# Lower halves of the latent attention's weights made by GpSimd, and a split of the latent made four norms later

**Trace summary.** One profiled execution on the slowest core, in us unless ns is written; L12 is line 12 of the kernel. 1 busy time (PEld: TensorE's weight loads), 2 busy tenths in 40 slices (PEclk: granted clock), 3 DMA queues, 4 the chain that ended last, 5 costly groups with the idle time before them and its releaser, 6 DMA issues. The chain is left out here.

```text
span 2703.2 us, 36812 instructions
## 1 busy us (share of the span) xinstructions
PE 2546.5 (94%) x14963; PEld 2153.8 (80%) x14963; DVE 1682.6 (62%) x2725; ACT 990.2 (37%) x1361; POOL 113.4 (4%) x148
## 2 busy tenths in 40 slices
PE   7999988999999999988999999999999888989997
PEld 2888887888888888965668989987778887767786
DVE  4888875457667776544436766746877775354734
ACT  4226544432211222344434322324642223344632
POOL 0110000000000000000000000000610000000000
PEclk9999999999999999999999999999999999999999
DMA  6650002223344333321013444322220001312232
GB/s 239 190 164 31 16 17 78 79 78 90 99 140 133 94 105 104 89 73 45 10 40 109 133 148 133 120 91 71 78 80 9 17 9 40 101 51 67 80 101 85
DMA packets 62107, 232.28 MB, mean 86 GB/s; under 512 B 6898, under 2 KB 9586, under 8 KB 61299
## 3 DMA queue, kind: packets, MB, share of 16 engines
q1 hardware_dynamic: 46962, 175.40, 19.9%
q0 software_dynamic: 14976, 54.53, 6.6%
HBM read 227.02 MB, written 2.10 MB: 85 GB/s over the span
## 5 line engine op out<-in xcount | busy, mean ns | idle before, releaser
L378 DVE TENSOR_TENSOR w_lo<-w_raw,w_hi 128x1024 fp32r<-128x1024 f32 (+4 forms) x284 | 350.2, 1233 | 396.8 <-ACT w_hi L337 391.2
L337 ACT ACTIVATE w_hi<-w_raw 128x1024 fp32r<-128x1024 f32 (+4 forms) x284 | 297.9, 1049 | 267.7 <-PE late_acc L459 93.4
L459 PE MATMUL mid_acc<-mid_h_hi,w_hi 128*128 128x258 f32 x832 | 279.4, 336 | 1.5 <-DVE mid_od_fq L627 1.0
L459 PE MATMUL mid_acc<-mid_h_hi,w_lo 128*128 128x258 f32 x832 | 279.0, 335 | 0.0
L459 PE MATMUL mid_acc<-mid_h_lo,w_hi 128*128 128x258 f32 x832 | 277.1, 333 | 0.0
L459 PE MATMUL late_acc<-late_h_hi,w_hi 128*128 128x258 f32 x704 | 199.3, 283 | 0.0
L459 PE MATMUL late_acc<-late_h_hi,w_lo 128*128 128x258 f32 x704 | 198.4, 282 | 0.0
L459 PE MATMUL late_acc<-late_h_lo,w_hi 128*128 128x258 f32 x704 | 197.6, 281 | 0.0
L459 PEld LDWEIGHTS mid_acc<-mid_h_hi,w_hi 128*128 128x128 f32 x832 | 157.3, 189 | 19.4 <-issue 2.4
L459 PEld LDWEIGHTS mid_acc<-mid_h_lo,w_hi 128*128 128x128 f32 x832 | 157.5, 189 | 18.6 <-issue 1.2
L459 PEld LDWEIGHTS mid_acc<-mid_h_hi,w_lo 128*128 128x128 f32 x832 | 156.8, 188 | 16.1
(11 more groups left out here) (552 smaller groups left out, 6154.1 us busy)
## 6 DMA issues: line engine op xcount, KB each, us to landing
w_raw<-in_up SPq DMA_DIRECT2D x88, 512.0 KB, 3.6
mid_side_raw<-in_ada_t POOLq DMA_DIRECT2D x48, 512.0 KB, 3.9
w_raw<-in_down SPq DMA_DIRECT2D x32, 704.0 KB, 4.0
qvz_side_raw<-in_ada_t POOLq DMA_DIRECT2D x32, 512.0 KB, 4.0
w_raw<-in_dn_qkv SPq DMA_DIRECT2D x25, 512.0 KB, 3.2
late_side_raw<-in_ada_t POOLq DMA_DIRECT2D x24, 512.0 KB, 4.2
w_raw<-in_da SPq DMA_DIRECT2D x18, 512.0 KB, 3.3
w_raw<-in_ev_qvz SPq DMA_DIRECT2D x16, 512.0 KB, 3.8
```

The lines of the kernel that those rows point to most:

```text
L337: nc.scalar.activation(K.whi[:, g % 2, 0:width], K.raw[:, g % 2, 0:width], ACT.Copy).then_inc(K.hi_done, 1)
L378: nc.vector.tensor_tensor(K.wlo[:, g % 2, 0:width], K.raw[:, g % 2, 0:width], K.whi[:, g % 2, 0:width].bitcast(F32), ALU.subtract).then_in ...
L459: last = nc.tensor.matmul(self.acc[i % len(self.acc)][:, at:at + width], left[:, j, cols], right[k][:, moving:moving + width], start=(k == ...
```

**Old kernel.**

| | us |
|---|---|
| time, median of 3 (2702.50 to 2712.41) | 2703.07 |
| the profiled execution's own time | 2705.02 |
| span of its profile | 2703.2 |
| TensorE matmuls busy in the span | 2546.5 (94%) |
| VectorE busy | 1682.6 (62%) |
| ScalarE busy | 990.2 (37%) |
| GpSimd busy | 113.4 (4%) |

**Reference program.**

```python
def mla_project(p, qa_w, w_qb, kva_w, w_kvb, qn_w, kn_w, cos, sin):
    q_lat = rms_norm(p[..., :Q_LORA], qa_w)                       # 384
    kv_lat = rms_norm(p[..., Q_LORA:Q_LORA + KV_LORA], kva_w)     # 256
    k_pe = rms_norm(p[..., Q_LORA + KV_LORA:], kn_w[MLA_NOPE:])   # 64
    q = (q_lat @ w_qb).reshape(bsz, t_len, MLA_HEADS, MLA_QK)     # 6 heads of 192
    kv = (kv_lat @ w_kvb).reshape(bsz, t_len, MLA_HEADS, MLA_NOPE + MLA_V_DIM)
    q_nope = rms_norm(q[..., :MLA_NOPE], qn_w[:MLA_NOPE])
    q_pe = rms_norm(q[..., MLA_NOPE:], qn_w[MLA_NOPE:])
    k_nope = rms_norm(kv[..., :MLA_NOPE], kn_w[:MLA_NOPE])
    ...
```

**Change tried.** A flow can be told to have its weights' lower halves made by GpSimd; the three flows of this block are told so, and the block gets a program for GpSimd. `Norms` takes the number of norms by which the split of a normed result (upper half on ScalarE, lower on VectorE) follows that norm; it was one, and is now four for the one job that has a split, the keys' and values' latent. The last two weight tiles of the block, which a later product reads, go over with `f3`.

```diff
@@ class Flow
+    def pool(self, pool):
+        K, nc = self.K, self.K.nc
+
+        def split(i):
+            if i >= self.n + self.then:
+                return
+            g, width = self.tile(i)
+            pool.wait_ge(K.hi_done, g + 1)
+            for wait in self.matmuls_done(i - 2):
+                pool.wait_ge(*wait)
+            nc.gpsimd.tensor_tensor(K.wlo[:, g % 2, 0:width], K.raw[:, g % 2, 0:width],
+                                    K.whi[:, g % 2, 0:width].bitcast(F32), ALU.subtract).then_inc(K.lo_done, 1)
+        for i in range(self.given, self.n + self.then):
+            split(i)
+
     def dve(self, dve):
         K, nc = self.K, self.K.nc
 
         def split(i):
-            if i >= self.n + self.then:
+            if self.low_on_pool or i >= self.n + self.then:
                 return
...
@@ class Norms, dve
         for j in range(n + 2):
-            if 2 <= j and self.jobs[j - 2][5]:
-                dve.wait_ge(self.hi_done, self.parts_by[j - 2])
-                hi, lo = self.jobs[j - 2][5]
-                for m, tile in enumerate(self.jobs[j - 2][0]):
+            made = j - 1 - self.parts_after
+            if 0 <= made < n and self.jobs[made][5]:
+                dve.wait_ge(self.hi_done, self.parts_by[made])
+                hi, lo = self.jobs[made][5]
+                for m, tile in enumerate(self.jobs[made][0]):
                     nc.vector.tensor_tensor(lo[m], tile, hi[m].bitcast(F32), ALU.subtract).then_inc(self.split, 1)
@@ class Norms, act
-            if 1 <= j <= n and self.jobs[j - 1][5]:
-                act.wait_ge(self.normed, j)
-                for tile, hi in zip(self.jobs[j - 1][0], self.jobs[j - 1][5][0]):
+            made = j - self.parts_after
+            if 0 <= made < n and self.jobs[made][5]:
+                act.wait_ge(self.normed, made + 1)
+                for tile, hi in zip(self.jobs[made][0], self.jobs[made][5][0]):
                     nc.scalar.activation(hi, tile, ACT.Copy).then_inc(self.hi_done, 1)
@@ layer1
-                      (A["od_kb"], 2), acc=acc, then=2)
-            norms = Norms(K, "oqk")
+                      (A["od_kb"], 2), acc=acc, then=2, low_on_pool=True)
+            norms = Norms(K, "oqk", parts_after=4)
...
-                      ready=[[(norms.split, k + 1)] for k in range(2)])
+                      ready=[[(norms.split, k + 1)] for k in range(2)], low_on_pool=True)
...
-                         (four_.done, 2), then=2)
+                         (four_.done, 2), then=2, low_on_pool=True)
...
+                @block.gpsimd
+                def _(pool):
+                    for f in (f1, f2, f3):
+                        f.pool(pool)
```

More of the change, by code:

```diff
@@ L227, in __init__ @@
                  rms_of=None, acc=None, after=None, split_turn=1, parts=1, then=1, ready=None, scaled=None,
-                 makes=None, square=None, rms_ps=None):
+                 makes=None, square=None, rms_ps=None, low_on_pool=False):
         nc = K.nc
@@ L235, in __init__ @@
         self.on_act, self.on_dve, self.split_turn, self.ready = on_act, on_dve, split_turn, ready
-        self.given_acc, self.scaled, self.makes = acc, scaled, makes
+        self.given_acc, self.scaled, self.makes, self.low_on_pool = acc, scaled, makes, low_on_pool
         if acc is not None and acc[0].shape[1] == 1024:
@@ L1901, with __init__ @@
     TURNS = 3
-    def __init__(self, K, name):
-        self.K, self.nc, self.name = K, K.nc, name
+    def __init__(self, K, name, parts_after=1):
+        self.K, self.nc, self.name, self.parts_after = K, K.nc, name, parts_after
         (self.squared, self.total, self.logged, self.rooted, self.normed, self.hi_done, self.split) = K.signals(
@@ L2115, with __init__ @@
 class ByToken(Flow):
-    def __init__(self, K, c, name, w, n, k_pieces, width, hi, lo, T, dst, nxt, acc, after, dst_free, then=1):
+    def __init__(self, K, c, name, w, n, k_pieces, width, hi, lo, T, dst, nxt, acc, after, dst_free, then=1,
+                 low_on_pool=False):
         self.k_pieces, self.width, self.dst, self.dst_free = k_pieces, width, dst, dst_free
@@ L2124, in __init__ @@
                           for turn in range(1, T // P)] + [(0, lambda act, f, i: self.take(act, i, T // P - 1))],
-                         [], nxt, acc=acc, parts=T // P, after=after, then=then)
+                         [], nxt, acc=acc, parts=T // P, after=after, then=then, low_on_pool=low_on_pool)
         self.hi, self.lo = hi, lo
```

**After the run.** The edit hardly moved the run time (-0.3%).

| | before | after |
|---|---|---|
| time, median of 13 runs each, us | 2705.85 (2702.50 to 2712.77) | 2698.57 (2694.13 to 2700.23) |
| ratio, 95% interval | | 0.997 (0.9962 to 0.9977) |
| span of the profile, us | 2703.2 | 2698.3 |
| from the block's first matmul to the attention's first, us | 111.3 | 99.9 |
| from there to the first matmul behind the attention, us | 112.3 | 113.8 |

The kernel became 8 us faster by the ratio. The two stages of the last rows together took 223.6 us before and 213.7 after, 9.9 less. In the profiled executions the block began 2.3 us later after the change (1186.6 against 1184.4 us), and 2.7 us were lost again behind the attention; neither belongs to the change's code.

A forecast was written before the change was run, and what follows sets the result against it. The prediction took TensorE to set the block's pace, idling mostly for norms' squares that VectorE made late. Its terms, 11 + 3 - 1.5 - 2 = 10.5 us less, gave 2692.5 us, with a range of 2686 to 2700.5.

The forecast's parts named there:

- Idle time regained: TensorE's seven waits for squares in the block: 12 of 13.3 us back, less 1 us at the values' first tile, 11 us.
- Clock regained: Two stretches with long waits, granted clock 0.81 and 0.82 of full speed: shorter waits give 3 us back.
- The later split: The latent's upper halves, 1.6 us on ScalarE, now ahead of the Fourier copies where TensorE is full: costs about 1.5 us.
- The block's end: The last weight's subtraction, 1024 columns on GpSimd, estimated at 3.3 us where it took 1.22 us: costs 2 us more.
- The feared case: GpSimd's and VectorE's subtractions slow each other, each of 17 weight tiles 1 us late: gain eaten, about 2709 us.

**Why the prediction was right in its mechanism, and where its terms missed.**

The main cause of the measured outcome is the order of VectorE's queue. VectorE works its queue in order, and each weight's lower half, which must wait for ScalarE's upper half, stood directly ahead of the next norm's square. TensorE needs that square's sum in its own fixed order. With the lower halves moved to GpSimd alone the kernel took 0.997 of the time before, by the ratio the whole gain. With the split made later alone it took 1.0003. With the split made later and the lower halves left on VectorE, but put behind the squares instead of ahead of them, it took 0.9943, and TensorE's waits for squares fell from 13.3 to 0.4 us. So neither GpSimd nor a lighter VectorE was needed. That kernel was 15.4 us faster by the ratio; the block and the attention account for 14.8 of them in its profile, against 9.9 with the change. Not all of its lead over the change need be the order's, since a stretch 700 us later (1990 to 2040 us) also ran at full clock there, and why is open. The Trainium skill, "TensorE: Matmul & The Clock Gate", says in its section "Architectural detail: the array is 16× 32×32, not 1× 128×128", under engine queue depths, that ScalarE's and VectorE's queues are strictly first in, first out; the traces agree, a square never overtook the lower half ahead of it.

The prediction said 10.5 us less, 2692.5 us, within 2686 to 2700.5. Measured were 8.1 us less by the ratio, and 2698.57 us, inside the range and above its middle. Some 2.8 of the 6 us between 2692.5 and 2698.57 are no fault of the terms: the prediction counted from 2703.07 us, the median of three, and the median of 13 is 2705.85. Both that the outcome lies within 0.5% and that squares were the limit held. Term by term:

- **Idle time regained, said to be 11 us: mis-sized.** TensorE's waits for squares fell from 13.3 to 1.2 us, as said (12), though the 1.2 us are no rest of the old seven waits but a new one, at the fourth norm. And lower halves themselves became waits of 1.7 and 1.3 us, of which the prediction had 1. The earlier of the two is not GpSimd's doing alone: ScalarE waited 1.1 us for that weight's load, which the longer wait before had hidden, and with the lower halves on VectorE, behind the squares, the wait there was still 1.2 us. Net 9.1 us.
- **Clock regained, said to be 3 us: mis-sized, 1.7 us.** The two falls before cost 5.1 us. They went, but the new stalls brought new ones, of 1.7 us at the fourth norm and 1.7 us at the attention's start.
- **The later split, said to cost 1.5 us, on ScalarE alone: the step that missed.** The prediction put the lower halves of the latent "where VectorE has room". ScalarE's part was right (the wait for a Fourier copy rose from 0.3 to 1.8 us). VectorE had idle time there, but its subtractions could start only when the upper halves were done, and the next square was queued behind them:

```profile
1209.33 1.56 ACT L2009 ACTIVATE mid_od_kv_hi<-mid_od_kv 128x768 fp32r<-128x768 f32 x2
1210.92 2.64 DVE L1949 TENSOR_TENSOR mid_od_kv_lo<-mid_od_kv,mid_od_kv_hi 128x768 fp32r<-128x768 f32 x2 [4.74 <-ACT mid_od_kv_hi L2009]
...
1211.38 1.36 POOL L378 TENSOR_TENSOR w_lo<-w_raw,w_hi 128x384 fp32r<-128x384 f32 x1 [4.33 <-ACT w_hi L337]
...
1211.62 0.70 PE L2042 MATMUL ft_psc<-ft_c,mid_od_fq 128*128 128x256 f32 x2 [1.77 <-ACT x L2065]
1213.48 0.68 DVE L1957 TENSOR_TENSOR od_s_area<-od_s_area 128x512 f32<-128x512 f32 x1
...
1214.21 1.74 PE L1983 MATMUL oqk_ps<-od_s_area,ones 128*128 128x512 f32 x2 [1.20 <-DVE od_s_area L1957]
```

  That is the same fault as the one the change takes away: two subtractions that wait for ScalarE, ahead of a square. GpSimd's subtraction beside them made it worse by 0.8 us. With the weights' lower halves on VectorE, behind the squares, and the split in the same place, the two took 1.83 us and not 2.64, and TensorE waited 0.4 us and not 1.2:

```profile
1209.21 1.83 DVE L1949 TENSOR_TENSOR mid_od_kv_lo<-mid_od_kv,mid_od_kv_hi 128x768 fp32r<-128x768 f32 x2 [4.21 <-ACT mid_od_kv_hi L2009]
...
1211.69 1.76 PE L1983 MATMUL oqk_ps<-od_s_area,ones 128*128 128x512 f32 x2 [0.39 <-DVE od_s_area L1957]
```

  The low clock was there too (0.85 over 10 us). The 1.2 us and the low clock of the stretch (1.7 us) were not in the prediction. With GpSimd still making the lower halves and the split six norms later instead of four, where ScalarE idles, the block was 3.3 us shorter and the kernel took 0.9952 of the time before.
- **The block's end, said to cost 2 us: mis-sized, 1.2 us, and a clock fall behind it.** The last subtraction, 1024 columns, does end the block, but it took 2.34 us, not 3.3. The row that the estimate came from, 1.67 us for 512 columns, was taken where VectorE was being slowed as well (in the kernel before, its line L2605 took 1.51 us at 1976.39 us and 0.48 us at 1987.04), and is no rate of GpSimd by itself.

```profile
1283.81 2.34 POOL L378 TENSOR_TENSOR w_lo<-w_raw,w_hi 128x1024 fp32r<-128x1024 f32 x1 [2.80 <-ACT w_hi L337]
1286.50 2.90 PE L2211 MATMUL la_ps_s<-od_s_kn,od_s_area 128*128 128x256 f32 x4 [2.46 <-PEq L2375]
```

  The attention behind it took 113.8 to 113.9 us in all three kernels whose last subtraction was GpSimd's, and 112.3 in all three whose last was VectorE's; the low clock at its start is in the former alone. That the 2.5 us of idle time brings it is likely but was not tried by itself.

The idle times of the block (18.1 us before, 11.4 after, the small ones included) and the clock give 6.7 + 1.7 = 8.4 us of the 9.9 us that block and attention shrank; the other 1.5 us stand in none of the trace's waits and were not traced further. The feared case, that GpSimd and VectorE slow each other and every tile comes late by 1 us, did not come: they did slow each other, but of GpSimd's 18 lower halves TensorE's matmuls stood idle for two.

**What to carry to other kernels.**

Where an engine with much idle time holds up another one, look at what stands directly ahead of the late instruction in its queue, and what that waits for, before moving work to another engine: a reordering on VectorE gave 0.9943 where the move to GpSimd gave 0.997 (in the block and the attention, 14.8 us against 9.9). Work that is put off must go where neither its engine nor the one that feeds it is followed by something that the limiting engine needs soon; idle time on one engine in that stretch doesn't show this. When a wait is taken away, price what stands right behind it (here a load, a stall and the clock that fell with it).

**What the runs showed of the hardware.**

GpSimd and VectorE held each other up when both subtracted or multiplied two tensors from on-chip memory. In the changed kernel:

```profile
1266.36 1.80 POOL L378 TENSOR_TENSOR w_lo<-w_raw,w_hi 128x768 fp32r<-128x768 f32 x1 [3.15 <-ACT w_hi L337]
```

```profile
1266.65 2.33 DVE L1957 TENSOR_TENSOR od_s_area<-od_s_kn 128x768 f32<-128x768 f32 x1 [0.64 <-ACT od_s_kn L2342]
```

The same square took 0.95 us with GpSimd idle (at 1256.34 us). The two overlapped for 1.5 us (1266.65 to 1268.16), and VectorE's took 1.4 us longer: in the overlap it hardly moved, while GpSimd's kept its pace (1.82 us for 768 columns with VectorE idle). Here GpSimd's had begun 0.3 us earlier. Where the square had begun first (1188.38 us, 0.12 us ahead), it kept its 0.95 us and GpSimd's 384 columns took 1.68 us; where GpSimd's began first (1197.61 us), 384 columns took 1.00 us and the square of 512 columns beside them 1.10 us in place of 0.69. So in these three pairs the later one was held up. The latent's two lower halves took 2.64 us beside GpSimd and 1.83 us with the weights' lower halves on VectorE, where GpSimd was idle. The Trainium skill, "GPSIMD Engine Reference", section 1, says that its on-chip memory interfaces are shared with VectorE, with contention against instructions of two such inputs; the traces agree. Its section 4.1 puts GpSimd at about half VectorE's speed for two inputs; here 1024 columns took 2.34 us on GpSimd and 1.23 us on VectorE, 1.9 times, which agrees.
